# Moving the value projection to the third place among seven, and the last head pair's normalization behind the first scores

### What is the reference?

```python
px = modulate(rmsnorm(x, norm_mix), m3, m4) @ w_mix_in      # 512 tokens
pc = modulate(rmsnorm(ctx, norm_mix), mc3, mc4) @ w_mix_in  # 256 context tokens
q, k, v, gb, gc, u = split_heads(px, q_norm, k_norm)        # q, k: rmsnorm of each head
qc, kc, vc, _, _, _ = split_heads(pc, q_norm, k_norm)       # 8 query heads, 2 key heads of 64
a = latent_attention(apply_rope(q), apply_rope(k), v, kc, vc)   # softmax over 768 keys
sc = gb * short_conv3(gc * u, conv_w)                       # 512 channels
mix = concat([rmsnorm(a, attn_out_norm), rmsnorm(sc, conv_out_norm)])
x = x + m5 * (mix @ w_mix_out)
```

### What does the change do?

The order of the first seven units goes from 4, 0, 5, 1, 2, 3, 6 to 4, 0, 6, 5, 1, 2, 3. The `ones` and `rot` of the last query pair (unit 3, number 5) then fall into the second list, behind the first scores and two tiles, with their parts on every engine. ScalarE rounds a normalized pair (`rounded`) at the start of a unit, ahead of that unit's `head_root`, where it did so behind it. In the second list the order of events is made the same for all odd `m`; the exponentials (`attend`) and divisions (`divided`) of all scores come at the score's own event, where some were put behind the read-out of a gate or behind the convolution's product; the taps of the convolution (`convolved`) come with the next score; and three roundings of mixed channels move from turns 17, 25 and 27 to 28, 29 and 30.

```diff
-MIX_UNITS = [4, 0, 5, 1, 2, 3, 6]
+MIX_UNITS = [4, 0, 6, 5, 1, 2, 3]
-MIXED = [17, 25, 27]
 def qkv_order():
-        before = MIX_UNITS[j - 1] if j else None
+        before = MIX_UNITS[j - 1] if j else 6
-            if ev[3] == (2 if i == 6 else 3) and before is not None:
+            if ev[3] == 3 and before != 6:
 def attention_order():
         if m == 0:
-            out += tiles[0:2] + [("vturn", 0)] + tiles[2:4] + [("vturn", 1)]
+            out += tiles[0:2] + [("ones", 5), ("rot", 5), ("vturn", 0)] + tiles[2:4] + [("vturn", 1)]
             tiles = tiles[4:]
-        if m % 4 == 1:
-            out += [a, b] + tiles[0:2] + score + tiles[2:4] + [("value", m // 2)] + tiles[4:]
-        elif m % 2 == 0:
+        if m % 2 == 0:
             out += [a] + score + tiles[0:2] + [b] + tiles[2:]
...
 # ScalarE, first list
-            if j:
+            if j and MIX_UNITS[j - 1] == 6:
+                values_in()
+            elif j:
                 taken_in(MIX_UNITS[j - 1])
+            if j > 1 and MIX_UNITS[j - 2] != 6:
+                rounded(NORMED.index(MIX_UNITS[j - 2]))
             if j == 1:
                 ada_row(7, 1)
             highs(split_of("w_mix_in", ev[2]) - 1 - (j == 0), last)
         elif ev[0] == "ones":
             head_root(ev[1])
-            if ev[1]:
-                rounded(ev[1] - 1)
-    rounded(5)
-    values_in()
+    taken_in(MIX_UNITS[-1])
+    rounded(4)
 # ScalarE, second list
         if ev[0] == "score":
-            if ev[1] % 4 != 3:
-                attend(2 * ev[1])
-                attend(2 * ev[1] + 1)
+            attend(2 * ev[1])
+            attend(2 * ev[1] + 1)
+        elif ev[0] == "ones":
+            head_root(ev[1])
         elif ev[0] == "mm":
             if ev[3] == 0:
                 highs(split_of("w_mix_in", ev[2]) - 1, last)
             elif ev[3] == KT - 1 and (ev[2] - 7) % 3 < 2:
                 conv_in(ev[2] - 7)
-                if (ev[2] - 7) % 3 == 1:
-                    p = (ev[2] - 7) // 3
-                    attend(8 * p + 6)
-                    attend(8 * p + 7)
         elif ev[0] == "turn":
             turned(ev[1])
-            if ev[1] in MIXED:
-                mixed_hi(MIXED.index(ev[1]))
+            if ev[1] == 5:
+                rounded(5)
+            if 28 <= ev[1] < 31:
+                mixed_hi(ev[1] - 28)
 # VectorE, first list
         elif ev[0] == "ones":
+            if ev[1]:
+                remainder(ev[1] - 1)
+            else:
+                ada(7)
+                scales(2, 7, "norm_ffn2")
             head_root(ev[1])
         elif ev[0] == "rot":
             rotated(ev[1])
-            if ev[1]:
-                remainder(ev[1] - 1)
-            if ev[1] == 1:
-                ada(7)
-                scales(2, 7, "norm_ffn2")
-    remainder(5)
 # VectorE, second list
+    tapping = None
         if ev[0] == "score":
             for n in (2 * ev[1], 2 * ev[1] + 1):
                 largest(n)
-            if ev[1] == 0 or ev[1] % 4:
-                for n in (2 * ev[1], 2 * ev[1] + 1):
-                    divided(n)
+            for n in (2 * ev[1], 2 * ev[1] + 1):
+                divided(n)
+            if ev[1] == 4:
+                remainder(5)
+            if tapping is not None:
+                convolved(tapping)
+                tapping = None
+        elif ev[0] == "ones":
+            remainder(4)
+            head_root(ev[1])
+        elif ev[0] == "rot":
+            rotated(ev[1])
         elif ev[0] == "vturn":
             values(ev[1])
         elif ev[0] == "mm":
             if ev[3] == 0:
                 lows(split_of("w_mix_in", ev[2]) - 1, last)
             elif ev[3] == KT - 1 and (ev[2] - 7) % 3 == 2:
-                i = (ev[2] - 9) // 3
-                conv_product(i)
-                if i < 3:
-                    divided(8 * i + 8)
-                    divided(8 * i + 9)
-                convolved(i)
+                tapping = (ev[2] - 9) // 3
+                conv_product(tapping)
+                if tapping == 3:
+                    convolved(tapping)
         elif ev[0] == "turn":
-            if ev[1] in MIXED:
-                mixed_lo(MIXED.index(ev[1]))
+            if 28 <= ev[1] < 31:
+                mixed_lo(ev[1] - 28)
```

More of the change, by code:

```diff
@@ L847, in __init__ @@
                     r.use(("ada", 7, 1), s.ada_row, 16)
-                elif i == MIX_UNITS[2]:
+                elif i == MIX_UNITS[1]:
                     r.use(("adaturn", 7), s.ada_m, 10)
@@ L864, in __init__ @@
                     r.use(("score", n), s.exp, n + 1)
+            elif ev[0] in ("ones", "rot"):
+                self.normed(r, s, ev)
             elif ev[0] == "turn":
@@ L1257, in tensor @@
                 ada_units(7, ev[3] // 4, range(ev[3] % 4, ev[3] % 4 + 1))
-            if i == MIX_UNITS[2] and ev[3] == 5:
+            if i == MIX_UNITS[1] and ev[3] == 5:
                 ada_turn(7)
@@ L1273, in tensor @@
             w.then_inc(ins, s.v_turn)
+        elif ev[0] == "ones":
+            head_sums(ev[1])
+        elif ev[0] == "rot":
+            rotate(ev[1])
         elif ev[0] == "score":
```

### Where does the old version spend its time?

The page is one execution under the profiler, slowest core; times in us unless marked ns, Lnnn a source line. Parts: engine busy times, 40 slices in busy tenths (PEclk is TensorE's granted clock), DMA queues, the critical chain, the costliest instruction groups (busy, mean ns, idle before and its releaser), DMA issues.

```text
span 2821.1 us, 37389 instructions
## 1 busy us (share of the span) xinstructions
PE 2745.4 (97%) x14613; PEld 2225.4 (79%) x14613; DVE 1485.7 (53%) x2101; ACT 1144.8 (41%) x1709; POOL 476.2 (17%) x281
## 2 busy tenths in 40 slices
PE   8999999999999999998999999999999999999999
PEld 4888888876667788887888888888878877788887
DVE  6734535256667533337655566653267765644443
ACT  4221212225564422234655555554366663432221
POOL 0000000011002000003434454433422222100000
PEclk9999999999999999999999999999999999999999
DMA  6422313234113332323211121111211113233232
GB/s 237 149 83 77 123 63 105 65 114 144 46 38 143 97 97 88 100 90 105 66 53 48 51 68 61 61 46 38 83 54 59 60 54 107 90 99 96 91 101 77
DMA packets 69872, 241.79 MB, mean 86 GB/s; under 512 B 8218, under 2 KB 8346, under 8 KB 69314
## 3 DMA queue, kind: packets, MB, share of 16 engines
q1 hardware_dynamic: 62032, 221.28, 24.4%
q10 hardware_dynamic: 7666, 18.13, 1.9%
HBM read 232.74 MB, written 6.64 MB: 85 GB/s over the span
## 4 chain that ended last, share of the span: by engine, by line
PE 85%; DVE 7%; ACT 6%; issue 1%; DMA 1%; ACTq 0%; DVEq 0%; POOL 0%; SPq 0%; POOLq 0%
PE ps L1113 62%; PE ps L1511 3%; PE ps L1612 2%; PE ps L1408 2%; PE ps L1448 2%; PE ps L1315 1%; PE ps L1336 1%; PE ps L1440 1%; PE ps L1143 1%; ACT r L466 1%; DVE UT L473 1%; ACT w_hi L466 1%; DVE f_t L484 1%; PE ps L1469 1%; ACT DT L466 1%
## 5 line engine op out<-in xcount | busy, mean ns | idle before, releaser
L1113 PE MATMUL ps<-Nh,w_hi 128*128 128x512 f32 (+1 forms) x1808 | 660.0, 365 | 9.3 <-DVE Nl L473 4.9
L1113 PE MATMUL ps<-Nl,w_hi 128*128 128x512 f32 (+1 forms) x1808 | 629.6, 348 | 0.0
L1113 PE MATMUL ps<-Nh,w_lo 128*128 128x512 f32 (+1 forms) x1808 | 627.5, 347 | 0.0
L466 ACT ACTIVATE w_hi<-w_raw 128x1024 fp32r<-128x1024 f32 (+1 forms) x352 | 368.2, 1046 | 638.4 <-PE ps L1113 522.4
L473 DVE TENSOR_TENSOR w_lo<-w_raw,w_hi 128x1024 fp32r<-128x1024 f32 (+1 forms) x242 | 299.3, 1237 | 281.1 <-ACT w_hi L466 271.1
L1113 PEld LDWEIGHTS ps<-Nh,w_hi 128*128 128x128 f32 x1808 | 342.2, 189 | 80.1 <-issue 29.9
L1113 PEld LDWEIGHTS ps<-Nl,w_hi 128*128 128x128 f32 x1808 | 342.1, 189 | 50.5 <-issue 5.8
L1113 PEld LDWEIGHTS ps<-Nh,w_lo 128*128 128x128 f32 x1808 | 342.0, 189 | 44.2
L473 POOL TENSOR_TENSOR w_lo<-w_raw,w_hi 128x1024 fp32r<-128x1024 f32 x110 | 270.9, 2463 | 604.0 <-ACT w_hi L466 600.2
L1113 PE MATMUL ps<-x1h,w_hi 128*128 128x512 f32 (+1 forms) x784 | 272.1, 347 | 2.3 <-DVE x1l L484 2.3
L1113 PE MATMUL ps<-x1l,w_hi 128*128 128x512 f32 (+1 forms) x784 | 266.5, 340 | 0.0
(11 more groups left out here) (358 smaller groups left out, 4660.5 us busy)
## 6 DMA issues: line engine op xcount, KB each, us to landing
w_raw<-in_w_in SPq DMA_DIRECT2D x132, 512.0 KB, 3.5
w_raw<-in_w_proj SPq DMA_DIRECT2D x89, 512.0 KB, 3.5
w_raw<-in_w_ada SPq DMA_DIRECT2D x52, 512.0 KB, 4.0
w_raw<-in_w_out SPq DMA_DIRECT2D x48, 448.0 KB, 3.2
w_raw<-in_w_out SPq DMA_DIRECT2D x24, 512.0 KB, 3.5
w_raw<-in_w_mix_in SPq DMA_DIRECT2D x19, 512.0 KB, 3.5
w_raw<-in_w_bdn SPq DMA_DIRECT2D x16, 512.0 KB, 3.5
w_raw<-in_w_mix_out SPq DMA_DIRECT2D x8, 512.0 KB, 3.5
```

The source lines that it names most:

```text
L466: self.then_inc(self.e.activation(out, in_, func, **kw), sem)
L1113: ins = e.matmul(out[:, 512 * j:512 * j + n], a[:, kk, :], x[:, kk, c0:c0 + n], start=k == 0 and p == 0, stop=k == nt - 1 and p == 2)
```

### What were the times without the change?

| | |
|---|---|
| time, median of 3 runs | 2825.0 us (2822.94 to 2829.34) |
| profiled execution: its time, its span | 2822.94 us, 2821.1 us |
| TensorE matmul busy | 2745.4 us (97%) |
| VectorE busy | 1485.7 us (53%) |
| ScalarE busy | 1144.8 us (41%) |
| GpSimd busy | 476.2 us (17%) |
| chain that ended last | PE 85%, DVE 7%, ACT 6% |

### What happened to the run time?

Run time went up by 1.0%.

The changed kernel takes 2854.86 us (median; 2853.36 to 2861.99) against 2827.17 us before in the runs beside it: a ratio of 1.0104, 95% interval 1.0083 to 1.0126. It is slower by 1.04%, 27.7 us between the medians. In the profiled executions the spans are 2851.2 us and 2821.1 us, 30.1 us apart.

What follows compares the result with a forecast made beforehand. The prediction took TensorE to bound the kernel where the change acts. It added +7 us at the start of the attention and +9 us for the rest, +16 us in sum, to 2841 us, between 2831 and 2852 us.

Steps and rivals of the forecast that it cites:

- That only TensorE's idle time can move: Where the change acts, TensorE bounds the kernel; no product is added or removed, so only its idle time can move.
- First step: Start of the attention: last pair's normalization ahead of the value copy lengthens the second value transpose's wait, about +7 us.
- Second step: Rest of the attention: softmax calls ahead of bank read-outs, 1 to 2 us at some eleven places, partly replacing waits; +9 us.
- The way to the other side: Attention: VectorE and ScalarE slack lets early values and uniform order remove some 9 us of waits, 2816 us; faster 0.07.

### Why the prediction had the direction and missed the size

The prediction was slower by 16 us, to 2841 us and at most 2852 us; the kernel got slower by 27.7 us, to 2854.86 us.

**Main cause.** In the attention, TensorE waits for the one PSUM bank through which twelve convolution units pass, because the operation that reads it out now stands behind softmax calls in the same engine's order. These waits (for gate_c, gate_b and the convolution's product) rose from 1.7 us to 21.5 us in the trace. With the second list alone changed (exponentials and divisions at the score, taps at the next score, one order for all odd blocks), and the projections untouched, the kernel already took 2848.58 us against 2825.32 us, with 20.7 us of these waits; so the larger part comes neither from the earlier values nor from the last pair. The smaller part is the late start of the attention: with the first list's move alone (the values third, the last pair behind the first scores) the kernel took 2839.7 us, and the stretch up to the end of the second value transpose grew by 10.0 us. The two increases, 23.3 and 14.4 us, come to more than the 27.7 us of the whole change, partly because code that is the same also took longer in these runs. TensorE's idle time adds: from the start of the seven projections to the end of the attention it grew by 14.6 and 8.4 us, and by 23.3 us with both.

**That only TensorE's idle time can move.** Right as to the main part: from the last product of the modulation's rows ahead of the seven projections to the first tile of the product after the attention, the profiled execution grew by 26.8 us, of which idle time is 23.3 us. But the prediction left out the products' own time, which grew by 3.5 us at a lower granted clock. Two waits of the same kind in the changed kernel show how this cost comes and goes; the clock was 1.00 ahead of both. The first 3 us behind a wait for gate_b of 2.30 us, and the first 3 us behind one of 2.28 us (the clock is the third column from the end):

```profile
862.40:865.40 3.00, 2.96 (x10) 2.60 (x11) 0.82 (x1) 2.05 (x4) 0.00 (x0) 0.50 0.00 0
781.80:784.80 3.00, 2.97 (x18) 2.31 (x20) 0.82 (x1) 2.75 (x5) 0.00 (x0) 1.00 0.00 0
```

Behind the wait that ended at 862.44 us the clock was at half, the 1.2 GHz level, and 10 products started in 3 us; behind the one that ended at 781.83 us it was at full speed and 18 of the same sequence did. The Trainium skill, "TensorE: Matmul & The Clock Gate", section "HAM oscillation — how this bites in real kernels", tells that idle gaps between products can throttle the clock again, so that the next ones start slow; the trace agrees for the first of these two gaps, with 0.50 behind it, and not for the second, with 1.00. What decides between the two was not found.

**First step: the start of the attention, +7 us.** The prediction let the last pair's normalization, now ahead of the value copy, delay that copy until the wait at the second value transpose was about 10 us long. From the projections to the end of that transpose idle time grew by 7.8 us (3.5 to 11.3 us), near the forecast; the stretch grew by 9.9 us, the other 2.1 us being products at a lower clock. The agreement is in part luck, for the idle time does not lie in one wait, as forecast, but in three: 1.5 us in the projections, 4.2 us ahead of the first scores, whose PSUM bank the pair before still held, and 5.6 us at the transpose. That the pair before would end behind the first scores, an estimate of 3 us, came out as the scores themselves waiting 4.2 us. The copy came 10.6 us after the first reduction of the scores instead of 5.9 us. When the values were put ahead of the last pair again, the wait at the transpose fell from 5.0 to 2.1 us and 2.9 us appeared at the second scores, so the delay is the pair's own chain over ScalarE and VectorE, wherever it is put among the first scores. That rounding a pair ahead of the next pair's root makes this chain later (ScalarE waited 2.75 us for it, and the logarithm came 5.1 us after the head sums began) is read from the trace alone and was not tried by itself.

**Second step: the read-outs, +9 us. This is the step that failed, by its size.** The mechanism was as told: two exponentials ahead of the read-out of gate_c, two divisions ahead of the convolution's product, taps after the next softmax. So was the count: 1 to 2 us were forecast at some eleven places, less the waits that existed, and the trace has eleven. They came to 21.5 us, 2.0 us each on average and up to 3.6 us, at the upper end of the forecast or above it. The forecast also took off too much: eleven waits at the middle of its range, 1.5 us, are 16.5 us, and +9 us takes 7.5 us off that, while TensorE's whole idle time from the second value transpose to the end of the attention had been 6.1 us. All of that did go, and the net is +15.4 us of idle time and +1.4 us of products at a lower clock, 16.9 us in place of 9. Runs of the parts show what the waits are made of. The exponentials alone added 6.5 us of idle time and left the old 2.3 us wait for probabilities standing; divisions and taps alone added 3.6 us. Both, with the roundings moved to turn 28, added 11.7 us, the last wait for gate_c being 1.6 us longer; that this is due to the roundings is read from the timeline and was not tried by itself. The uniform order for odd blocks, which the sum had not priced, brought it to 14.6 us, with 3.0 us more in the waits for gate_b.

**The way to the other side.** The prediction's rival was that an earlier value projection and a uniform order remove nearly all waits, some 9 us. The waits for probabilities (2.3 us) and for the read-outs of their transposes (1.2 us) did go, and larger ones took their place. The earlier values have no part in that: with the first list's move alone these waits were 3.0 and 1.7 us, with the second list alone they were gone. Nor were the values what was late: in the changed kernel VectorE copies them right behind its last product of the pair (731.31 us, where that product ended at 731.20 us), without waiting for the projection.

**The remainder.** 3.3 us of the 30.1 us between the two profiled executions lie outside the stretches that the change touches, in code that is the same. The 2.7 us of them behind the attention are idle time, since the products took 1906.2 us there against 1906.3 us before; most of it stands at one kind of wait in a later stage, for ScalarE's `r`, 4.7 us against 3.1 us. Why it grew stays open.

### What carries over to other kernels?

Where one PSUM bank is handed from unit to unit, the operation that reads it out belongs directly behind the unit in its engine's order; a call that itself waits for another engine, put ahead of it, cost TensorE here 0.95 to 3.6 us at each of eleven hand-overs. Such waits add up place by place, and a forecast may set against them only as much as the stretch's existing idle time holds. When work is moved across a stage, ask also which bank it holds and who takes that bank next: moved behind, it may give back the wait at another instruction.

### What was not expected of the hardware?

Idle time of the experiments added (8.4 us with the first list and 14.6 us with the second, 23.3 us with both), but their lengths did not: in the same stretch the products' busy time grew by anything up to 4.3 us with the granted clock, which was 0.99 with the exponentials alone and 0.96 without the order for odd m. A gap of 2.3 us was once followed by products at half speed and once at full speed. In three kernels (the second list alone, its exponentials alone, its divisions and taps alone) the clock was also lower (0.88 to 0.90 against 0.95) in 100 us that begin 1000 us behind the attention, in code that is the same. All the code behind the attention took 1957.6 us before, 1960.3 us in the changed kernel and 1968.2 to 1968.5 us in these three, nearly all of the difference to these three being products' time (1906.3 against 1917.6 to 1917.8 us). Even one program did both: six executions with divisions and taps alone took 2830.1 to 2830.6 us at a mean clock of 0.990, or 2836.4 to 2836.9 us at 0.987 and 0.988. Why stays open.
